# A decoder step on one core: the K cache multiplied inside the first projection, the V cache inside the prompt's attention, squares summed as their tiles are made, a chunk loop on registers

**Profiler page.** The page is one execution under the profiler, slowest core; times in us unless marked ns, Lnnn a source line. Parts: engine busy times, 40 slices in busy tenths (PEclk is TensorE's granted clock), DMA queues, the critical chain, the costliest instruction groups (busy, mean ns, idle before and its releaser), DMA issues. The chain is left out here.

```text
span 4050.0 us, 80552 instructions
## 1 busy us (share of the span) xinstructions
PE 3593.1 (89%) x34581; PEld 3357.1 (83%) x34581; DVE 1545.0 (38%) x2287; ACT 935.4 (23%) x1142; POOL 53.6 (1%) x72
## 2 busy tenths in 40 slices
PE   8998997766268779899988799999999999999998
PEld 7998995533167758699984698999999999999997
DVE  3223444511666554423211223433443334334333
ACT  3111112300434343313212113221111112211212
POOL 0000000000000100000000000000000000000000
PEclk9999998977689989899999899999999999999999
DMA  4332227988100026522234421222222222222222
GB/s 159 109 115 86 88 88 298 410 339 357 52 23 3 5 94 222 198 100 73 83 151 166 182 93 64 93 94 93 86 94 85 94 95 94 84 95 95 84 94 74
DMA packets 102435, 497.43 MB, mean 123 GB/s; under 512 B 13121, under 2 KB 19522, under 8 KB 66114
## 3 DMA queue, kind: packets, MB, share of 16 engines
q1 hardware_dynamic: 97538, 476.96, 31.5%
q0 software_dynamic: 4672, 17.01, 1.1%
HBM read 472.35 MB, written 21.58 MB: 122 GB/s over the span
## 5 line engine op out<-in xcount | busy, mean ns | idle before, releaser
L1956 PE MATMUL ps<-hf_hi,whi_f 128*128 128x260 f32 x2816 | 568.6, 283 | 19.4 <-DVE x L1946 9.5
L1956 PE MATMUL ps<-hf_hi,wlo_f 128*128 128x260 f32 x2816 | 568.3, 283 | 0.0
L1956 PE MATMUL ps<-hf_lo,whi_f 128*128 128x260 f32 x2816 | 567.4, 283 | 0.0
L185 ACT ACTIVATE whi_f<-raw 128x2048 fp32r<-128x2048 f32 x132 | 252.8, 1915 | 970.3 <-PE ps L1956 948.0
L1956 PEld LDWEIGHTS ps<-hf_hi,whi_f 128*128 128x128 f32 x2816 | 435.0, 189 | 21.3 <-DVE x L1946 10.7
L1956 PEld LDWEIGHTS ps<-hf_hi,wlo_f 128*128 128x128 f32 x2816 | 435.0, 189 | 0.0
L1956 PEld LDWEIGHTS ps<-hf_lo,whi_f 128*128 128x128 f32 x2816 | 433.9, 189 | 0.0
L189 DVE TENSOR_TENSOR wlo_f<-raw,whi_f 128x2048 fp32r<-128x2048 f32 x132 | 302.6, 2292 | 146.9 <-ACT whi_f L185 146.9
L223 PE MATMUL ps<-h_hi,whi_a 128*128 128x260 f32 x1600 | 324.0, 284 | 29.1 <-DVE h_lo L268 17.9
L223 PE MATMUL ps<-h_hi,wlo_a 128*128 128x260 f32 x1600 | 323.8, 284 | 0.0
L223 PE MATMUL ps<-h_lo,whi_a 128*128 128x260 f32 x1600 | 323.5, 284 | 0.0
(11 more groups left out here) (366 smaller groups left out, 5347.9 us busy)
## 6 DMA issues: line engine op xcount, KB each, us to landing
raw<-w SPq DMA_DIRECT2D x262, 1024.0 KB, 4.8
page_ring<-kc SPq DMA_DIRECT2D x128, 512.0 KB, 6.2
page_ring<-vc SPq DMA_DIRECT2D x128, 512.0 KB, 6.5
mem_ring<-mkc SPq DMA_DIRECT2D x8, 2048.0 KB, 18.0
mem_ring<-mvc SPq DMA_DIRECT2D x8, 2048.0 KB, 16.2
qkv<-ev_a POOLq DMA_DIRECT2D x24, 260.0 KB, 2.3
qkv_head<-qkv SPq DMA_DIRECT2D x8, 780.0 KB, 7.4
rkv<-xt SPq DMA_DIRECT2D x4, 1040.0 KB, 8.5
```

The source lines that it names most:

```text
L185: act.activation(whi[:, u, :], raw[:, u, :], ACT.Copy).then_inc(whi_done, 1)
L1956: mm = pe.matmul(ps[:, 2 * u + s, 0:m], wt[:, wslot, kcol:kcol + 128], t[:, k, a:a + m], start=(first and wt is whi and t is th), stop=(la ...
```

**Timings so far.**

- median of 3 runs: 4053.18 us
- the profiled execution: 4051.76 us, of which its span is 4050.0 us
- TensorE busy in the span: 3593.1 us (89%), mean granted clock 0.947 of full
- VectorE, ScalarE busy: 1545.0 us (38%), 935.4 us (23%)
- moved by DMA: 497.43 MB, mean 123 GB/s

**Computes.**

```
h = rmsnorm(x, g_mix);  pin = h @ w_in                      # 24 tiles of q,k,v and 26 tiles for RWKV-7
prompt, each of 8 heads:  softmax of two score maps (causal), w = p0 - lam * p1,  o = w @ v
sample, each of 8:        scores of q against 16 pages of cache_k (128 positions each, from page_table)
                          and the new k;  softmax;  w = p0 - lam * p1;  o = w @ (16 pages of cache_v, new v)
RWKV-7:                   8 chunks of 64 tokens, each a triangular solve and a state update
x += concat(y_rwkv, rmsnorm(o)) @ w_o
x += cross_attention(rmsnorm(x, g_cross) @ w_cq, memory keys, memory values) @ w_co
x += (silu(rmsnorm(x) @ w_gate) * (rmsnorm(x) @ w_up)) @ w_down
y = rmsnorm(x, g_final)
```

**Patch.**

1. `project` takes `paged`. In the first projection after k = 2, 6, 10 and 14 of each odd block from 9 to 23 TensorE multiplies four K pages (`KeyPages.product`), so each pair of blocks does the 16 pages of one sample. The page ring, the queries and the scores lie in the room of `rkv`, which the next projection fills later. VectorE adds the scores in the odd blocks and places the next queries. SP issues the pages behind the weight blocks of the pair. The scores (1 MB) go to memory during the next projection and come back before the softmax.
2. The softmax of the sample scores stands before the prompt's attention; its block follows one in which SP also issues the first 8 V pages. `two_pages` in the attention now multiplies V pages; the V stage is gone. VectorE's `add_of` is gone from it, `place` makes the operand of the V pages (1024 columns).
3. TensorE's chunk loop is a register loop of 7 turns and a last one written out. Its waits are for register values, and in 21 places of the body a semaphore increment stands behind the wait.
4. Squares. Where the input comes from memory (`qkv`, `ck`), VectorE adds the 16 squared tiles and TensorE sums the one total within block 1, after k = 11. Where it is `x` (`cq`, FFN, final norm), the projection before squares and adds each tile of x as it is evacuated (`Squares`, `tail`), and the sum and the inverse root come ahead of block 0's low parts and block 1's high part. The final norm's squares and gains are done in the FFN's last turn, its stores are of two tiles each.

The core of the diff, with long parts cut:

```diff
+            def square(self, act, tile, u, count):
+                act.wait_ge(self.added, count + 1)
+                act.activation(self.sq[:, u, :], tile, ACT.Square).then_inc(self.done, 1)
+            def add(self, dve, u, count):
+                dve.wait_ge(self.done, count + 1)
+                dve.wait_ge(self.added, count + 2)
+                dve.tensor_tensor(self.acc[:, :], self.acc[:, :], self.sq[:, u, :], ALU.add).then_inc(self.added, 1)
...
@@ block_product
+                    if batch is not None and k % 4 == 2:
+                        paged.product(pe, batch, k // 4)
+                    if sums and k == 11:
+                        pe.wait_ge(added, KT - 1)
+                        sum_squares(pe, stat[1][:, 2, :])
@@ SP in project
+                        if paged:
+                            paged.load_first(sp)
+                            with sp.Fori(tp, n // 2 - 1) as t:
+                                for u in range(2):
+                                    load_block(sp, t * 2 + (g0 + u), u)
+                                paged.load(sp, t - tp, False)
@@ ScalarE in project
+                        if u == 0 and squared:
+                            act.wait_ge(ms_done, len(spans))
+                            inverse_root(act, stat[0][:, 0:T], rms_done, 0)
-                            if k >= 2:
-                                act.wait_ge(ssq_done, k - 1)
-                            act.activation(sq[:, k % 2, 0:T], src[:, k, :], ACT.Square).then_inc(sq_done, 1)
+                            if k >= 3:
+                                act.wait_ge(added, k - 2)
+                            act.activation(sq[:, k % 2 if k else 2, 0:T], src[:, k, :], ACT.Square).then_inc(sq_done, 1)
+                        weight_hi(act, whi, g0 + 2, 0, h0 + 1)
@@ VectorE in project
+                            for k in range(1, KT):
+                                dve.wait_ge(sq_done, k + 1)
+                                if k > 1:
+                                    dve.wait_ge(added, k - 1)
+                                dve.tensor_tensor(sq[:, 2, 0:T], sq[:, 2, 0:T], sq[:, k % 2, 0:T], ALU.add).then_inc(added, 1)
+                            if pages and u:
+                                paged.add(dve, t - tp)
                             dve.wait_ge(pe_done, t * 2 + (g0 + u + 3))
                             evac(dve, t * 2 + u, u, t)
                             weight_lo(dve, whi, wlo, t * 2 + (g0 + u + 2), u)
+                            if tail:
+                                tail.add(dve, u, t * 2 + (s0_ + u))
+                        if pages:
+                            paged.place(dve, t - tp + 1)
@@ TensorE in project
-                        if u == 0 and stat:
-                            for k in range(KT):
-                                pe.wait_ge(sq_done, k + 1)
-                                for i, (a, m) in enumerate(spans):
-                                    mm = pe.matmul(bank[4 + i][:, 0:m], C("ones"), stat[1][:, k % 2, a:a + m],
+            turn0 = 4
+            def load_first(self, sp):
+                sp.dma_start(self.ids[:, :], pages).then_inc(self.ids_in, 16)
+                sp.wait_ge(self.ids_in, 16)
+                for n in range(SLOTS):
+                    load_page(sp, kc, self.ids, self.ring, n, self.used, 0, n, self.landed)
+                sp.wait_ge(self.stored, 16 * DA_HEADS)
+                sp.dma_start(self.qs, qkv[0:DA_HEADS, :, SEQ:TOK].rearrange("k p n -> p k n")).then_inc(self.qs_in, 16)
+            def load(self, sp, b, last):
+                for pg in range(SLOTS, PAGES if last else PAGES + SLOTS):
+                    load_page(sp, kc, self.ids, self.ring, b * PAGES + pg, self.used, 0, pg % SLOTS, self.landed)
+            def product(self, pe, b, group):
+                if group == 0:
+                    pe.wait_ge(self.placed, b + 1)
+                pe.wait_ge(self.scored, b * 4 + (group + 1))
+                for k in range(4):
+                    pg = 4 * group + k
+                    pe.wait_ge(self.landed[pg % SLOTS], b * 32 + 16 * (pg // SLOTS + 1))
+                    for h in range(DA_HEADS):
+                        rows = slice(32 * (h % 4), 32 * (h % 4) + 32)
+                        mm = pe.matmul(ps[rows, 6 + group % 2, k * 128:k * 128 + 128], self.cur[:, h * 32:h * 32 + 32],
+                                       self.ring[:, pg % SLOTS, h * 128:h * 128 + 128], start=(h < 4), stop=(h >= 4))
+                    mm.then_inc(self.used, 1)
+            def prepare(self, dve):
+                dve.sem_inc(self.used, SLOTS)
+                dve.memset(self.sc, 0.0).then_inc(self.ready, 1)
...
+                dve.wait_ge(self.qs_in, 16)
...
+            def add(self, dve, b):
+                dve.wait_ge(self.scored, b * 4 + 2)
+                for group in range(4):
+                    dve.wait_ge(self.used, b * PAGES + (SLOTS + 4 * group + 4))
+                    to = self.sc[:, 512 * group:512 * group + 512]
+                    dve.tensor_tensor(to, ps[:, 6 + group % 2, :], to, ALU.add).then_inc(self.scored, 1)
@@ attention
+                        for n in range(SLOTS):
+                            load_page(sp, vc, tab, ring, n, page_used, 0, n, page_in)
...
-                                    pe.wait_ge(scored, t * 8 + (hh * 4 + i + 1))
                                     two_pages(t, hh, i, 0)
@@ chunk loop
+                                pe.sem_inc(pe_woke, 1)
                                 four(q, 0, 4, 5)
...
-                        for c in range(NCH):
-                            body(c, c == NCH - 1)
+                        turns_of(pe, body)
@@ FFN, after the turns
+                    for k in range(KT):
+                        act.wait_ge(out_done, (FFC - 1) * 24 + (j0 + 8 + k + 3))
+                        squares.square(act, x[:, k, :], k % 2, s0_ + k)
+                        act.activation(x[:, k, :], x[:, k, :], ACT.Copy, scale=V("g_final", k)).then_inc(fin_gain, 1)
...
+                    for k in range(0, KT, 2):
+                        dve.tensor_tensor(x[:, k:k + 2, :], x[:, k:k + 2, :], rstd_g[:, :].unsqueeze(1).to_broadcast([128, 2, TOK]),
+                                          ALU.mult).then_inc(fin_dve, 1)
```

More of the change, by code:

```diff
@@ L264, in _ @@
                         weight_lo(dve, whi, wlo, g0 + u, u)
+                        if u == 0 and squared:
+                            mean_squares(dve)
                         if u == 0 and src is not None:
@@ L672, in body @@
                                     place(t, hh)
-                                if turns.index((hh, i)) or not first:
-                                    add_of(t, *turns[turns.index((hh, i)) - 1], turns.index((hh, i)))
                                 dve.wait_ge(A.sem, at(t, A, f"e{hh}{i}1"))
@@ L1491, in decoder_kernel @@
         x = sb(stack, "x", [128, KT, TOK])
+        squares = Squares("x", x)
         mixed = ExitStack()
@@ L1608, in _ @@
                     sp.wait_ge(y_in, 128)
-            project("wo", WO0, KT, ah, al, whi, wlo, SPANS, add_to_x, y)
+                @block.vector
+                def _(dve):
+                    squares.reset(dve)
+            project("wo", WO0, KT, ah, al, whi, wlo, SPANS, add_to_x, y, tail=squares)
         mixed.close()
@@ L1824, in decoder_kernel, with _ @@
             wlo = sb(st, "wlo_e", [128, 2, BLK], f32r)
-            project("co", CO0, KT, ah, al, whi, wlo, SPANS, add_to_x, qc)
+            with nc.Block() as block:
+                @block.vector
+                def _(dve):
+                    squares.reset(dve)
+            project("co", CO0, KT, ah, al, whi, wlo, SPANS, add_to_x, qc, tail=squares)
         late.close()
@@ L1910, in body @@
                             lo_of(0)
+                            dve.wait_ge(ssq_done, 1)
+                            for i, (a, m) in enumerate(SPANS):
+                                dve.tensor_scalar(rstd[:, a:a + m], ps[:, 4 + i, 0:m], 1.0 / D, 1e-6, ALU.mult, ALU.add).then_inc(ms_done, 1)
+                            squares.reset(dve)
                             for k in range(KT):
@@ L1960, in body @@
                     def body(c, first, last):
+                        if first:
+                            for s, (a, m) in enumerate(SPANS):
+                                mm = pe.matmul(ps[:, 4 + s, 0:m], C("ones"), squares.acc[:, a:a + m], start=True, stop=True)
+                            mm.then_inc(ssq_done, 1)
                         for i in range(8):
@@ L1968, in body @@
                             mm.then_inc(pe_done, 1)
-                            if first and i == 0:
-                                for k in range(KT):
-                                    pe.wait_ge(sq_done, k + 1)
-                                    for s, (a, m) in enumerate(SPANS):
-                                        mm = pe.matmul(ps[:, 4 + s, 0:m], C("ones"), sq[:, k % 2, a:a + m], start=(k == 0), stop=(k == KT - 1))
```

(8 more changed lines are left out.)

442 lines of the change are left out of this document (244 added, 198 removed).

**Outcome.** Change in run time: -2.8%.

The changed kernel takes 3940.06 us (median of 4 runs, 3934.93 to 3940.85) where the kernel before took 4054.13 (4 runs of the same session, 4050.43 to 4055.36): a ratio of 0.9717, 95% interval 0.9701 to 0.9734, 114 us less. Forecast were 126 us less, 3926.8.

The account below looks back on a forecast made before the run. TensorE was taken to bound the projections and DMA the cache stages (640 to 1000 us). Terms from -165 (caches) to +66 (K products) sum to -126.4; 4051.8 - 126.4 + 1.4 = 3926.8 us, range 3905 to 3950 (chance 0.58).

Parts of the forecast that it names:

- What bounds the kernel: Projections are bound by TensorE, 640 to 1000 us by DMA; one load moves into the first projection, costing TensorE time there.
- K and V caches: Attention, softmax and V stage: 195 us (8.5 SP issues, 18 softmax, 169 attention) in place of 360, so -165 us.
- I take 169 us: Attention with V pages: 67.7 MB at 407 GB/s in 166 us, some 162 at best pace, plus start and end.
- 155 if heads are then limited by their own chain: Lower bound of the gain in attention, softmax and V stage, in us, where -165 was taken.
- The start and the end: Attention: 4 us before the first page is used, 3 us from the last issue to the last product.
- K products: First projection: 32 groups of four pages at 1.72 + 0.35 us, +66 us; one stall at the ring's start, +8 us.
- no steady stall: First projection: K pages arrive just in time (page 15 lands at 18.2 us, wanted at 18.3); a pair takes 31.3 us.
- Squares: Cheaper sums of squares: first projection -9.2 us, memory keys -4, cross projection -11.7, FFN -11.2, end -14.3.
- `wo` and `cq`: Cross projection's squares, done in the projection before: 15.0 - 1.8 - 1.5, so -11.7 us.
- FFN: FFN's squares: like the cross projection, with the sum's reset and one more program block, less slack: -11.2 us.
- The memory keys: Keys' squares added by VectorE: sums ready at 1493.7, block 2 at 1499.2 in place of 1503.15, so -4 us.
- Chunk loop: TensorE's register loop: waits 14.4 us (0.1 us at 18 places a chunk; bound 0.2 at 28), turns 2.5; together +15 us.

Follow-up runs that it names:

- run 3: Changed kernel with V pages of half the bytes (first 512 of 1024 columns loaded, instructions unchanged): 3935.36 us, ratio 0.9713.
- run 10: Changed kernel with the V pages' operand placed a head ahead and V pages of half the bytes, together: 3920.00 us, ratio 0.9677.
- run 2: Changed kernel with the V pages' stationary operand placed one head ahead: 3932.11 us, ratio 0.9707.
- run 6: Changed kernel with SP's 8 issues of the first V pages moved into the softmax's block: 3929.63 us, ratio 0.9704.
- run 7: Changed kernel with the K page ring free from the start and the samples' queries loaded by GpSimd's queue: 3927.59 us, ratio 0.9697.
- run 4: Changed kernel with half of the K page products (heads 0 to 3 only), same groups, waits and transfers: 3933.82 us, ratio 0.9709.
- run 1: Changed kernel with TensorE's chunk loop written out eight times again, without the 12 added increments: 3936.41 us, ratio 0.972.
- run 8: Kernel with the K ring free from the start, with K products in one group of 8 pages in each block from 8 on: 3925.02 us, ratio 0.9692.
- run 12: Changed kernel with the cross projection's sum of squares as before the change (64 records of products with ones in `cq`): 3947.85 us, ratio 0.9745.

**Why the prediction was right, point by point.**

**What bounds the kernel**: right. The load of 64 MB that was put beside the projection cost TensorE time there, and only that.

**K and V caches, the step that failed**: "I take 169 us" for the attention; it measured 182.7 (181.8 on average over nine traces), and with it -152.6 in place of -165. The sentence "VectorE ... gets a larger placing (1.2 us for 0.4 us, 8 times), beside the exponentials: nothing" is the wrong one. The placing does lie beside the exponentials, but TensorE waits for its end ahead of a head's first pages: 11.3 us in eight waits in the kernel before already, 16.9 with the larger placing. The prediction's own bound, "155 if heads are then limited by their own chain", stands for an attention of 360 - 155 - 8.5 - 18 = 178.5 us, and that is what run 3 measured for the chain (178.9). So the bound was the right case, and the transfer's 169 us the wrong one; the chain needs 22.4 us a head (run 3) and gets to 20.6 only without the placing's wait (run 10). The start and the end (7 us in my sum) were 5 us short besides: in run 2, at the transfer's pace, 67.7 MB at 418 GB/s are 162 of 174.5 us. The ring of 8 stands full through the softmax and can't be filled further until the first head's products begin, and the last head has only half of its pages still to load. The 8.5 us of SP's issues (8.2 in run 6) and the 18 us of softmax (17.3) were right.

**K products, +66 and +8**: 2.07 us a group, as taken; the start cost 9.9 (run 7), not 8, and 1.4 us more are the lower clock behind the idle 4.0 us ahead of block 2, which the table counts here and not with the squares. Of "no steady stall" the trace shows the truth and run 4 how narrow it was.

**Squares**: the first projection -8.1 at block 2's start (VectorE's adds came 0.80 us apart, not 0.72) and -6.7 behind it, `wo` and `cq` -11.7 and the end -14.6 by their own steps; FFN -9.9, 1.3 short in this execution: its first blocks gained 12.4 us, and the loop behind them, unchanged, took 2.4 us longer. The memory keys failed: block 2 started only 0.8 us earlier against the stage's start, not 4, since the one sum came 1.0 us later than taken (1412.87) and block 2 stood 7.6 us behind it, not 5.5; the low clock at both idle times (0.61 from 1410 to 1420 us, 0.71 in the 10 us behind) then took 2.4 us.

**Chunk loop, +15**: mis-sized; it measured 2.7 in the trace and 2 to 3 by run 1. TensorE's waits for a register's value and the loop's turns cost 0.35 us a chunk. The 0.2 us from the attention's loop, by which I bounded a wait, fits the change of tiling (0.31 us for going in and out, runs 4 and 8). All 28 waits and the turn together lie far under one gap of the FFN's (1.65 us). The Trainium skill, "Runtime: NRT & Kernel Launch", Instruction fetch mechanics, lets a taken branch stall if its target isn't in the current two pages of 256 instructions. By those, as an estimate, a turn of the chunk's 704 matmuls with as many weight loads would stall too, and no such stall is seen. The section also gives TensorE's instruction memory as 2048 instructions: by that figure the chunk's body would fit and the FFN's (1152 matmuls by the trace, with their loads) would not, as the rows have it. No run here varies a body's length.

**The total**: between the two profiled executions 15.7 us of the forecast are missing. The attention's 12.4, the projection's 4.4 with its squares, the keys' 5.2, the FFN's 1.3 and 5.0 in stages that the change does not touch stand against 12.3 of the chunk loop and 0.3 of the end. Some 5.5 us of the 15.7 need not be an effect of the change at all. From the last eviction of `cq` to the first of `co` the kernel before took 181.2 us and the changed one 184.3; of the experiments, whose code there is the changed kernel's, six took 181.2 to 181.4 and six 183.3 to 184.4. The FFN's loop, from the first eviction into x to the last, took 1435.6 before and 1438.0 in the changed kernel, and 1434.8 to 1438.1 in the experiments. What puts one execution at one end or the other stays open. That the median came within 13.3 us of the forecast is partly luck: two errors of 12 us, the attention and the chunk loop, cancelled.

**What to carry to other kernels.**

A transfer moved beside a stage with room costs what its consumer adds there, and its ring has to turn in time: issues times slots plus one landing, against when the last slot is wanted. In the stage that becomes the shorter one, work out the chain of a unit anew with each operand that the moved work brings, look for its waits in the trace of before, and don't stop at the first limit found: here two lay 2% apart, and only lifting both showed the gain. Put an operand's making one unit ahead of its use, and issues that nobody waits for into a stage whose issuing engine is free.

**What the runs showed of the hardware that I had not expected.**

Waits for register values on TensorE cost next to nothing, 0.35 us for 28 of them and a loop's turn. A gain of TensorE time in one stage moved the lower clock in another: in the same place of the program, 16 records of 128x512 took 8.83 us in all twelve traces where 15 us of sums no longer stood some 250 us ahead, at a granted clock of 0.88 in the changed kernel, and 7.13 us in the two with the sums, at 1.00 in run 12. Over the longer stretch around it, 1 us of that or less was left. One stretch of the same code took 181.2 to 184.4 us in thirteen traces, so a gain of a few us has to be read in its own stage. SP's issues of pages take the same time with half the bytes (16 in 19.0 us in run 10, in 19.3 in run 2), 1.25 us each, which for 0.52 MB is 419 GB/s: so the issuing engine's pace and the DMA's (418 GB/s) lay side by side, and only the run with half the bytes told them apart.
